# Gate matrices of two expert lookups: two-byte maps of picks, gates in three eight-bit parts, three products summed in PSUM

## What was changed

Keys, iota and maps become bf16, and all lie in SBUF. `split_gates` writes each gate as three bf16 parts, high, middle and low, whose sum is the four-byte value. The map of second keys is the stationary operand of three products: with the first-key map times the high part, times the middle part, and times the low part, summed in PSUM. VectorE makes the high and middle maps; the low one is weighted where the only one was before: by ScalarE in the first lookup, by VectorE in the second.

```diff
--- before.py
+++ after.py
@@ -448,7 +448,6 @@
 
 
         ident, iota = param("ident"), param("iota")
-        turn_iota = ps[TURN_BANK][:, 3 * P:]
         neg_lam, lam_tmp, sub_gain = small[:, 0:1], small[:, 1:8], small[:, 8:9]
         cond_rows = param("bias")[:, 0:2 * D].rearrange("p (b k) -> p b k", b=2)
         mod_product = param("bias")[:, 2 * D:3 * D]
@@ -676,8 +675,13 @@
         i16f = take(HP, TOPK)
         picks = take(3, PH, TOPK)
         soft, soft_sum, soft_inv = take(PH, TOPK), take(PH), take(PH)
-        routed = take(3, T)
+        routed_at = HP * T + 2 * HP * NKEYS + 3 * HP * TOPK + 8 * PH * TOPK + 2 * PH
+        routed_keys = nc.alloc_sbuf_tensor_at("routed_keys", [P, 2, T], BF16, offset=work_at + 4 * routed_at)
+        gate_parts = nc.alloc_sbuf_tensor_at("gate_parts", [P, 2, T], BF16, offset=work_at + 4 * (routed_at + T))
+        routed_gates = work[:, routed_at + 2 * T:routed_at + 3 * T]
+        key_iota = nc.alloc_sbuf_tensor_at("key_iota", [P, P], BF16, offset=work_at + 4 * (routed_at + 3 * T))
         peer_high_at = 15744
+        assert routed_at + 3 * T + P // 2 <= peer_high_at
         gelu_at = peer_high_at + KC * T
         gelu_parts = {l: work[:, gelu_at:gelu_at + 4 * t].rearrange("p (a b t) -> p a b t", a=2, b=2) for l, t in ((0, DENSE[0]), (1, T))}
         assert gelu_at + 4 * T <= WORK
@@ -686,7 +690,8 @@
         up_high = high_low("up_high", [P, 3, D], params_at, lay["bias"][0])
 
         take = scratch()
-        first_mark, second_mark = take(2, SUB, P), take(2, SUB, P)
+        marks_of = nc.alloc_sbuf_tensor_at("marks", [P, 2, 4, SUB, P], BF16, offset=work_at)
+        take(2, 2, SUB, P)
         gate_tiles = {1: take(2, NKEYS, BLOCK)}
         at8 = lambda n: work[:, HP * T:HP * T + n]
         gate_tiles[0] = at8(2 * NKEYS * BLOCK).rearrange("p (a b c) -> p a b c", a=2, b=NKEYS)
@@ -1567,8 +1572,10 @@
 
                         wait_for(pe, gates_copied, 4 * (g0 + b - 1) + 2 * (q % 2) + c + 1)
                         for k in range(4):
-                            i = mm(ps[bank][:, k * P:k * P + P], second_mark[:, q % 2, 4 * c + k], first_mark[:, q % 2, 4 * c + k],
-                                   start=True, stop=True)
+                            second = marks_of[:, q % 2, 0, 4 * c + k, :]
+                            for part in (2, 3, 1):
+                                i = mm(ps[bank][:, k * P:k * P + P], second, marks_of[:, q % 2, part, 4 * c + k, :],
+                                       start=part == 2, stop=part == 1)
                         i.then_inc(gates_done, 1)
 
                 def up(n):
@@ -2026,7 +2033,8 @@
                     act.wait_ge(marks_ready, 2 * g0 + q + 1)
                     for k in range(SUB):
                         token = q * SUB + k
-                        i = A(first_mark[:, q % 2, k, :], first_mark[:, q % 2, k, :], ACT.Copy, scale=routed[:, 2, token:token + 1])
+                        last = marks_of[:, q % 2, 1, k, :]
+                        i = A(last, last, ACT.Copy, scale=routed_gates[:, token:token + 1])
                     i.then_inc(marks_weighted, 1)
 
                 def copy_rows():
@@ -2052,8 +2060,8 @@
                     if j not in picked:
                         continue
                     act.wait_ge(panel_done, p0 + 16 + picked[j] + 1)
-                    A(routed[:, :, tt * P:tt * P + P], ps[TURN_BANK][:, 0:3 * P].rearrange("p (a b) -> p a b", b=P),
-                      ACT.Copy).then_inc(routed_copied, 1)
+                    A(routed_keys[:, :, tt * P:tt * P + P], ps[TURN_BANK][:, 0:2 * P].rearrange("p (a b) -> p a b", b=P), ACT.Copy)
+                    A(routed_gates[:, tt * P:tt * P + P], ps[TURN_BANK][:, 2 * P:3 * P], ACT.Copy).then_inc(routed_copied, 1)
                 for b in range(blocks):
                     for q in range(2 * b, 2 * b + 2):
                         if l == 0 and q == 0:
@@ -2621,7 +2629,7 @@
                 copied_panels(name, 0, [pq[:, 0:nt, c, :] for c in range(HP - 4)], s)
                 copied_panels(name, HP - 4, [pq[:, 0:nt, c, :] for c in range(HP - 4, HP)])
                 dve.wait_ge(bank_free, at[name]["free"] + HP)
-                steps.count(V.tensor_copy(turn_iota, iota))
+                steps.count(V.tensor_copy(key_iota[:, :], iota))
                 b0, e0, r0 = at[name]["peer"], at[name]["peer"] * NKEYS, at[name]["rtile"]
                 blocks, g0 = DENSE[l] // BLOCK, b0 * DENSE[0] // BLOCK
                 gates, behind = routing_units(l)[1], routing_panels(l)[3]
@@ -2649,6 +2657,17 @@
                         dve.wait_ge(picked_done, q)
                         V.scalar_tensor_tensor(picked_sum, row, picked_acts[:, k:k + 1], picked_sum, ALU.mult, ALU.add)\
                             .then_inc(picked_done, 1)
+
+                def split_gates(tt):
+
+
+                    gates_of, high, middle = (ap[:, tt * P:tt * P + P] for ap in (routed_gates, gate_parts[:, 0], gate_parts[:, 1]))
+                    link(V.tensor_copy(high, gates_of))
+                    link(V.tensor_tensor(gates_of, gates_of, high, ALU.subtract))
+                    link(V.tensor_copy(middle, gates_of))
+                    link(V.tensor_tensor(gates_of, gates_of, middle, ALU.subtract))
+                    if l == 1:
+                        link(V.tensor_copy(gate_parts[:, 1, TL + tt * P:TL + tt * P + P], gates_of))
 
                 def make_rows():
 
@@ -2734,25 +2753,32 @@
                     link(V.reciprocal(soft_inv, soft_sum))
                     if dense:
                         V.tensor_tensor(picks[:, 2], soft, spread(soft_inv, 2, TOPK), ALU.mult).then_inc(picks_ready, 1)
+                        if j - (l == 0) > 0:
+                            split_gates(ORDER[l][j - 1])
                         continue
                     first_key, second_key = (picks[:, m].rearrange("p a b -> p (a b)") for m in range(2))
                     link(V.scalar_tensor_tensor(pick_at_f, first_key, float(NKEYS), second_key, ALU.mult, ALU.add))
                     V.tensor_copy(pick_index, pick_at_f).then_inc(index_ready, 1)
                     V.tensor_tensor(pick_gates.rearrange("p (a b) -> p a b", a=PH), soft, spread(soft_inv, 2, TOPK), ALU.mult).then_inc(picks_ready, 1)
                 dve.wait_ge(routed_copied, r0 + DENSE[l] // P)
+                split_gates(ORDER[l][-1])
 
                 def marks(q):
 
                     wait_for(dve, gates_done, 4 * g0 + 2 * (q - 1))
                     tokens = slice(q * SUB, q * SUB + SUB)
-                    every = spread(turn_iota, 1, SUB)
-                    V.tensor_tensor(second_mark[:, q % 2], every, spread(routed[:, 1, tokens], 2, P), ALU.is_equal)
-                    first = first_mark[:, q % 2]
-                    V.tensor_tensor(first, every, spread(routed[:, 0, tokens], 2, P), ALU.is_equal).then_inc(marks_ready, 1)
+                    every = spread(key_iota[:, :], 1, SUB)
+                    second, first, high, middle = (marks_of[:, q % 2, k, :, :] for k in range(4))
+                    steps.count(V.tensor_tensor(first, every, spread(routed_keys[:, 0, tokens], 2, P), ALU.is_equal))
+                    V.tensor_tensor(second, every, spread(routed_keys[:, 1, tokens], 2, P), ALU.is_equal)
+                    steps.wait()
+                    V.tensor_tensor(high, first, spread(gate_parts[:, 0, tokens], 2, P), ALU.mult)
+                    V.tensor_tensor(middle, first, spread(gate_parts[:, 1, tokens], 2, P), ALU.mult).then_inc(marks_ready, 1)
                     if l == 0:
                         return
                     dve.wait_ge(marks_ready, 2 * g0 + q + 1)
-                    V.tensor_tensor(first, first, spread(routed[:, 2, tokens], 2, P), ALU.mult).then_inc(marks_weighted, 1)
+                    low = gate_parts[:, 1, TL + q * SUB:TL + q * SUB + SUB]
+                    V.tensor_tensor(first, first, spread(low, 2, P), ALU.mult).then_inc(marks_weighted, 1)
 
                 def split_up(n):
```

## The computation

```python
def peer(h, w_q, sub_keys, u, v):
    T, D = h.shape
    q = (h @ w_q).reshape(T, PEER_HEADS, 2, PEER_QDIM // 2)
    s = jnp.einsum('thpd,hpnd->thpn', q, sub_keys).astype(jnp.float32)
    sv, si = lax.top_k(s, PEER_TOPK)
    cand = (sv[:, :, 0, :, None] + sv[:, :, 1, None, :]).reshape(T, PEER_HEADS, PEER_TOPK * PEER_TOPK)
    fv, fi = lax.top_k(cand, PEER_TOPK)
    i1 = jnp.take_along_axis(si[:, :, 0], fi // PEER_TOPK, axis=-1)
    i2 = jnp.take_along_axis(si[:, :, 1], fi % PEER_TOPK, axis=-1)
    idx = (i1 * PEER_NKEYS + i2).reshape(T, PEER_HEADS * PEER_TOPK)
    g = jax.nn.softmax(fv, axis=-1).reshape(T, PEER_HEADS * PEER_TOPK)
    # for each token, over its 128 picks e:
    #   sum_e g[e] * gelu(h . u[idx[e]]) * v[idx[e]]
```

## The kernel as it stood

| | us |
|---|---|
| median of three runs | 4288.72 |
| profiled execution, its time | 4287.59 |
| profiled execution, its span | 4285.8 |
| TensorE matmul busy | 4187.1 (98%) |
| VectorE busy | 3071.4 (72%) |
| ScalarE busy | 1793.0 (42%) |
| GpSimd busy | 1331.9 (31%) |
| chain that ended last, share of the gate products (line 1570) | 3% |

### One profiled run, no edit

The page is one execution under the profiler, slowest core; times in us unless marked ns, Lnnn a source line. Parts: engine busy times, 40 slices in busy tenths (PEclk is TensorE's granted clock), DMA queues, the critical chain, the costliest instruction groups (busy, mean ns, idle before and its releaser), DMA issues.

```text
span 4285.8 us, 61414 instructions
## 1 busy us (share of the span) xinstructions
PE 4187.1 (98%) x24279; PEld 3729.0 (87%) x24279; DVE 3071.4 (72%) x4936; ACT 1793.0 (42%) x2976; POOL 1331.9 (31%) x699
## 2 busy tenths in 40 slices
PE   7999999999999999999999999999999999999999
PEld 5888778888888799867999999999999799998887
DVE  5775558877887686465599798788887675554776
ACT  3233352233233544263234786333334645444444
POOL 0000200000000100000378666777772058444443
PEclk9999999999999999999999999999999999999999
DMA  7543215544555364212477899999994166678884
GB/s 276 221 165 146 84 43 203 223 179 191 220 194 203 109 253 184 79 40 77 142 243 250 301 342 343 367 359 353 358 352 166 60 199 220 226 245 285 288 287 168
DMA packets 287199, 926.35 MB, mean 216 GB/s; under 512 B 19648, under 2 KB 171328, under 8 KB 212800
## 3 DMA queue, kind: packets, MB, share of 16 engines
q1 hardware_dynamic: 250048, 788.18, 51.8%
q0 software_dynamic: 36864, 134.23, 8.7%
HBM read 837.40 MB, written 84.93 MB: 215 GB/s over the span
## 4 chain that ended last, share of the span: by engine, by line
PE 86%; DVE 5%; DMA 4%; ACT 2%; POOL 1%; issue 1%; SPq 0%; ACTq 0%; POOLq 0%; DVEq 0%
PE bank L1132 25%; PE bank L1133 24%; PE bank L1134 24%; PE bank L1570 3%; DMA gates<-work 1%; PE bank L1325 1%; PE bank L1127 1%; PE bank L1122 1%; PE bank L1118 1%; PE bank L1337 1%; POOL weight_ring_low L2906 1%; PE bank L1362 1%; DVE work L2635 1%; DVE weight_ring_low L2246 1%; DMA work<-in_up_rows,work 1%
## 5 line engine op out<-in xcount | busy, mean ns | idle before, releaser
L2906 POOL TENSOR_TENSOR weight_ring_low<-weight_ring,up_high 128x1024 fp32r<-128x1024 f32 x233 | 586.4, 2521 | 1069.7 <-ACT up_high L1994 1067.6
L1134 PE MATMUL bank<-peer_h_high,weight_ring_low 128*128 128x256 f32 (+2 forms) x2240 | 698.3, 312 | 0.0
L1132 PE MATMUL bank<-peer_h_high,up_high 128*128 128x384 f32 (+1 forms) x2048 | 643.4, 314 | 14.3 <-POOL weight_ring_low L2906 7.4
L1133 PE MATMUL bank<-h_low,up_high 128*128 128x384 f32 (+1 forms) x2048 | 633.8, 309 | 0.0
L2081 ACT ACTIVATE down_high<-weight_ring 128x1024 fp32r<-128x1024 f32 x256 | 257.1, 1052 | 523.5 <-PE bank L1134 518.0
L1134 PE MATMUL bank<-h_high,weight_ring_low 128*128 128x512 f32 (+1 forms) x1280 | 463.9, 362 | 0.0
L1132 PE MATMUL bank<-h_high,in_high 128*128 128x512 f32 (+1 forms) x1216 | 441.1, 363 | 0.3
L1133 PE MATMUL bank<-h_low,in_high 128*128 128x512 f32 (+1 forms) x1216 | 440.8, 362 | 0.0
L2870 POOL TENSOR_SCALAR h<-work,params 128x256 f32<-128x256 f32 x12 | 11.8, 997 | 1376.7 <-PE bank L1477 874.6
L2662 DVE TENSOR_TENSOR weight_ring_low<-weight_ring,down_high 128x1024 fp32r<-128x1024 f32 x128 | 314.8, 2459 | 160.8 <-ACT down_high L2081 160.8
L1134 PEld LDWEIGHTS bank<-peer_h_high,weight_ring_low 128*128 128x128 f32 x2240 | 426.4, 190 | 3.7
(11 more groups left out here) (417 smaller groups left out, 10074.5 us busy)
## 6 DMA issues: line engine op xcount, KB each, us to landing
weight_ring<-in_up SPq DMA_DIRECT2D x128, 1024.0 KB, 6.0
weight_ring<-in_down SPq DMA_DIRECT2D x128, 1024.0 KB, 5.6
weight_ring<-in_mod_w SPq DMA_DIRECT2D x112, 1024.0 KB, 4.8
weight_ring<-in_ffn_in SPq DMA_DIRECT2D x88, 1024.0 KB, 6.9
weight_ring<-in_ffn_out SPq DMA_DIRECT2D x64, 704.0 KB, 5.7
gates<-work SPq DMA_DIRECT2D x40, 1024.0 KB
gelu<-work SPq DMA_DIRECT2D x64, 384.0 KB
work<-gates SPq DMA_DIRECT2D x32, 768.0 KB, 12.8
```

The lines of the kernel that those rows point to most:

```text
L1132: mm(dst, w_high, a_high, start=first, stop=False)
L1133: mm(dst, w_high, a_low, start=False, stop=False)
L1134: return mm(dst, w_low, a_high, start=False, stop=last)
L2906: G.tensor_tensor(ring_low[:, slot, w], ring[:, slot, w], up_high[:, n % 3, :].bitcast(F32), ALU.subtract)\
```

## Forecast, written ahead of the run

Outside the routing TensorE was taken to bound the kernel. The first lookup's +146 us and the second's +85 us, minus 20 to 30, sum to about +205 us: 4495 us predicted, range 4350 to 4560.

## On the chip

The edit cost 4.6% of the run time.

The changed kernel takes 4484.24 us (median of four runs, 4481.01 to 4488.51). Against the kernel before on the same chip, 4288.6 us, the ratio is 1.0459, 95% interval 1.0441 to 1.0477: 196 us slower.

The account below looks back on a forecast made before the run.

Parts of the forecast that it names:

- That the two-byte maps run no faster: VectorE's gate maps: two-byte operands with one value repeated innermost get no faster mode; at half time, 0.61 us, 4265 us.
- That operations with two SBUF inputs wait for GpSimd: Gate half blocks: a VectorE product with both inputs in SBUF took 2.38 us, ending 1.1 us after GpSimd's split; read as exclusion.
- That the moved iota exposes the comparisons: Gate half blocks: comparisons, 1.21 us beside a split with iota in PSUM, meet the exclusion once it moves to SBUF.
- All map operations meet it: Both lookups: every VectorE map operation was expected to meet the exclusion by GpSimd's 2.41 us splits.
- The size for a half: First lookup 9.1 us against 6.06, times 48 = +146 us; second 10.3 against 7.65, times 32 = +85 us.
- The return for splits in waits and earlier transfers: Some GpSimd splits fall into waits and later transfers arrive earlier for the slower pace: minus 20 to 30 us.
- The price of the rival without exclusion: Gate half blocks: if the two-byte maps run at 1.22 us without exclusion, +50 to +90 us; no separate chance given.
- TensorE's saving: Gate passes: 24 two-byte for 16 four-byte save about 0.3 us a half, 24 us if TensorE set pace; off the path.

## Afterwards

### Why the prediction was right, and which terms were off

**The main cause.** VectorE became the limit of both gate stretches, because it has two more products of 128x1024 a half, and because one of its operations with two inputs in SBUF is held for each of GpSimd's weight splits (the subtraction of the rounded part from the `up` weights, 128x1024). With those splits cut to 8 columns (and the products that read them given the rounded weights), everything else as changed, the kernel took 4294.0 us against 4484.2 and 4292.4 for the kernel before, measured beside it: the held time is worth 190 us and the entire loss. The same cut in the kernel before changed nothing (4292.9 us): there the splits held VectorE too, some 63 us in the first lookup (73 products with gathered rows took 2.10 us on average, not 1.21), but TensorE set the pace. With the two added products left out and the splits at full size it took 4298.1 us. The two effects do not add: either one alone leaves VectorE close to TensorE's pace, together they pass it by 2.3 us a half. I forecast 4495 us.

The windows of the two gate stretches show who is full. Changed kernel (columns: us, then busy us and count of PE, PEld, DVE, ACT, POOL, then granted clock, DMA share, GB/s):

```profile
2380.00:2775.00 395.00, 305.97 (x2274) 291.39 (x2275) 395.00 (x331) 223.31 (x567) 218.49 (x117) 0.90 0.71 238
```
```profile
3778.00:4087.00 309.00, 245.07 (x2259) 239.83 (x2260) 297.38 (x171) 113.10 (x187) 145.95 (x47) 0.90 0.57 181
```

Kernel before:

```profile
2370.00:2656.00 286.00, 283.54 (x1890) 282.09 (x1891) 256.59 (x240) 221.43 (x564) 184.99 (x117) 0.99 0.91 327
```
```profile
3654.00:3892.00 238.00, 236.55 (x2009) 236.35 (x2008) 132.38 (x110) 116.99 (x190) 112.84 (x48) 1.00 0.75 241
```

TensorE was full in both before (283.5 of 286, 236.6 of 238); after, VectorE is (395.0 of 395, 297.4 of 309), and TensorE idles.

**That the two-byte maps run no faster: right.** The comparisons and products of two-byte operands, one of which repeats a value innermost, take 1.21 us, as the four-byte ones took 1.22. The Trainium skill, Vector Engine (DVE) Microarchitecture Reference, section 5.1, reports that on trn2 a two-source operation with two-byte operands, one of them a single element read 16 times, ran in the 1× mode, one result a cycle. The trace agrees, here with an element read 128 times.

**That operations with two SBUF inputs wait for GpSimd: right, and this was the decisive step.** A product took 3.41 us when a split ran, 1.21 otherwise, and 1.22 on average with the splits cut to 8 columns. In the first lookup the two products took 108.8 and 107.0 us; at 1.21 us each they would take 58.1 and 56.9, so 101 us are waiting. The short splits shortened this stretch by 98 us (395.5 to 297.5). The Trainium skill, SBUF — State Buffer, "Who interferes with whom", states that a VectorE instruction with two inputs in SBUF contends with a GpSimd instruction that reads SBUF; the trace agrees.

**That the moved iota exposes the comparisons: right in kind, one part of the sum only.** With the iota back in PSUM, four bytes wide, and nothing else undone, the kernel took 4422.6 us, 62 less. Nearly all of that lay in the second lookup (53 us). In the first the comparisons were never held, 1.21 us on average: the split starts behind gathers that a picked product releases, so it always falls on a product of the maps. In the second lookup one of the two comparisons was held (2.18 us on average), the other not (1.22). "All map operations meet it" was too broad.

**The size for a half: somewhat too large.** I forecast 9.1 us in the first lookup and 10.3 in the second; it is 8.4 and 9.95. The step that was mis-sized is the cost of one operation: I took the duration, 1.21 us, but operations back to back start every 1.14 us. So 5.5 operations cost 6.25 us, not 6.7. The held time was 101/47 = 2.15 us a half, not 2.4. In the second the held time is 316.1 less 176 operations at 1.21, some 103 us or 3.2 a half where I had 3.6, and VectorE was idle for 0.4 a half.

**The return for splits in waits and earlier transfers: wrong.** I took off 20 to 30 us for it. In the first lookup VectorE has no wait left for a split to fall into, and in the second 11.6 us; each split held it for over 2 us in both. Outside the stretches, where earlier transfers would show, the span grew by 12.6 us, by 11 to 17 us in the traces of the three variants of the changed kernel, and by 1 us in the kernel before with short splits. Some 10 us of the 12.6 come before the first gate product, 2380.1 us against 2370.5. VectorE was busy 69.3 of the 70 us from 2300 to 2370 (60.9 before), now with the splitting of the gates too; its first map operation starts 7.3 us later (2372.9 against 2365.6), and two more products stand before the first gate product. The too large halves and the wrong sign here nearly cancel, 205 us forecast against 196; that the total came out this close is in part luck.

**The price of the rival without exclusion: too high.** I put the kernel at +50 to +90 us if the maps took 1.22 us and nothing were held. My own terms give less: four map operations and one and a half picked products are 6.7 us a half against 6.06, so 0.6 times 48, about 30 us, and nothing in the second lookup. With the splits cut to 8 columns, which comes near to that case, it was 2 us.

**TensorE's saving: off the path as said, and somewhat larger.** A half's gate passes went from 1.95 to 1.51 us, 0.44 less; I had allowed 0.3. Where TensorE nearly keeps the pace again it shows: the second stretch took 230.1 us with the two products left out, 225.8 with short splits, 237.2 before (235.5 in the kernel before with short splits). In the first, VectorE is at its limit in both (287.8 and 297.5 us against 286.1).

**The granted clock is not the cause.** It fell to a mean of 0.90 in both stretches, in turns between its levels of 2.4 and 1.2 GHz, after TensorE had begun to idle. Ahead of the first gate product TensorE stood still from 2372.7 to 2380.1 us; the clock was full up to 2376, half from 2378 and full again from 2386, as these windows of the changed kernel show (columns as above):

```profile
2374.00:2376.00 2.00, 0.00 (x0) 0.00 (x0) 2.00 (x3) 0.00 (x0) 0.00 (x0) 1.00 0.03 12
2378.00:2380.00 2.00, 0.00 (x0) 0.00 (x0) 2.00 (x3) 2.00 (x8) 0.00 (x0) 0.50 0.02 4
2386.00:2388.00 2.00, 2.00 (x18) 1.84 (x17) 2.00 (x1) 0.20 (x1) 1.75 (x1) 1.00 0.74 252
```

In the first lookup VectorE was busy throughout, so a faster TensorE would not have helped; in the second VectorE was idle for 11.6 of 309 us, the most that it could have given. With the splits short and the same 24 passes the clock stood at 0.99.

What stays open: how the exclusion would change if GpSimd's splits stood in another order against the maps. That was not tried. Nor is it known why the rest of the span is 11 to 17 us longer in every variant of the changed kernel, beyond the part ahead of the first gate product.

### What to carry to other kernels

Before moving work or an operand to VectorE, count for the stretch both its operations and the time that GpSimd holds them off: an engine that is 90% busy with waits inside its durations is nearly full (VectorE: 256.6 of 286 us), and a few more operations make it the limit. An operand in PSUM can be worth more than its smaller copy in SBUF, because a two-input operation with only one of them in SBUF ran beside GpSimd's split unheld: here 62 us of 4484. Price a chain of operations by the spacing of their starts, and check a saving on TensorE against the second-fullest engine before counting it.

### What the runs showed of the hardware that was not expected

GpSimd's indirect gathers are slower as well when VectorE's comparisons beside them have both inputs in SBUF. With the iota in SBUF they took 1.45 us on average (changed kernel: 71 gathers, 103.0 us; 1.44 with short splits); with it in PSUM 1.03 us, as in the kernel before (1.04), though the products stayed in SBUF:

```profile
L2924 POOL DMA_INDIRECT work<-in_up_rows,work x71 | 103.0, 1451 | 184.2 <-DVE work L2643 176.9 <-issue 7.3
```
```profile
L2925 POOL DMA_INDIRECT work<-in_up_rows,work x63 | 64.6, 1025 | 189.1 <-DVE work L2644 182.7 <-issue 6.4
```

The first line is of the changed kernel, the second of the one with the iota in PSUM. The gathers run beside the comparisons (2511.60 to 2513.56 in the timeline of the changed kernel), so I read it as the same exclusion in the other direction. Only the iota's place and width differ between the two kernels, so one of these is the cause; that it acts by exclusion is not shown.

GpSimd's splits grow too. In the second lookup they took 3.13 us on average, in the same stretch of the kernel before 2.39:

```profile
L2932 POOL TENSOR_TENSOR weight_ring_low<-weight_ring,up_high 128x1024 fp32r<-128x1024 f32 x50 | 156.4, 3128 | 171.5 <-ACT up_high L2001 171.3
```

An operation with a single input in SBUF is not always free of the hold either. Ahead of the first lookup VectorE casts the gates' rests of 128x128 to bf16. One such cast, beside a split of GpSimd, took 2.97 us and ended 0.09 us after it; the next took 0.23, and with short splits in the stretch all took 0.23.

```profile
2368.41 2.97 DVE L2667 CAST gate_parts<-work 128x128 bf16<-128x128 f32 x1
2368.90 2.39 POOL L2932 TENSOR_TENSOR weight_ring_low<-weight_ring,up_high 128x1024 fp32r<-128x1024 f32 x1
2372.33 0.23 DVE L2667 CAST gate_parts<-work 128x128 bf16<-128x128 f32 x1
```
